# Block two's input columns in another order with VectorE's work under them, output by tiles; block three's latent norm behind the retention's norm

### What does this kernel compute?

```python
def hybrid_layer(x, w_in, ...):            # block two
    proj = x @ w_in                        # 2956 columns
    # nsa q, compressed / selected / window keys and values, gates | moba q, k, v
    # | convolution input and gate | hgrn q, f, i, g
    # four attention kinds over 256 tokens in two tiles of 128
    # convolution branch: a * sigmoid(b), causal depthwise taps of width 31,
    #   layer norm, silu, pointwise product with conv_pw_w
    # hgrn branch: gated linear attention with log_sigmoid(f), head norm, gate
    # x = layer_norm(alpha * x + concat(nsa, moba, conv, hgrn) @ w_out)
    # x = layer_norm(alpha * x + relu(x @ w_ff1)**2 @ w_ff2)

def token_mixer(u, w_in, w_ret_o, q_norm, kv_norm, w_uq, w_ukv, w_mla_o, w_out, ...):   # block three
    rq, rk, rv, rg, c_q, c_kv, k_pe, gate_ret, gate_mla = split(u @ w_in)
    y_ret = head_norm(retention(rope(rq), rope(rk), rv))
    y_ret = (silu(rg) * y_ret) @ w_ret_o
    y_mla = mla(rmsnorm(c_q, q_norm), rmsnorm(c_kv, kv_norm), rope(k_pe), w_uq, w_ukv) @ w_mla_o
    return (sigmoid(gate_ret) * y_ret + sigmoid(gate_mla) * y_mla) @ w_out
```

### What was edited?

Block two's input columns are computed in another order: convolution input and gate, hgrn q and f, then the nsa and moba columns, then hgrn i and g. VectorE does all taps, the log sums, spans and parts, the key blocks and the weighing beside these columns, in another order than before, and ScalarE the exponents. The convolution's transposes, silu and pointwise product move into the same stage. LD lies in rows 4 and 5 of MOD instead of HTY. The linear attention's products stand between units 0, 1, 2 and 5 instead of 4, 5, 6 and behind the last; its merge is split over units 3 and 4, its head norm over 6 and 7. The turns of Y are split in halves: one between the last units, two behind them, one inside the output product. In block three VectorE's work on KPE, CQ and CKV stands behind the retention's norm, and the root for it behind the first half of the gates' columns. Instructions are moved; no arithmetic is added.

```diff
-    ("x1T", [], 4), ("convw", [], 1), ("in2", [4, 3, 2, 2, 2, 2], 0), ("cmp2", [1, 1], 3), ("ada3", [2] * 5, 1), ("masked3", [2], 2),
-    ("in_tile3", [2], 4), ("ada3b", [2], 4), ("pw2", [], 1), ("mix2T", [], 4), ("out2", [3, 1], 2), ("ada3c", [1, 1], 2), ("y2T", [], 2),
+    ("x1T", [], 4), ("in2", [3, 2, 4, 3, 3, 3], 1), ("cmp2", [1, 1], 3), ("ada3", [3, 4, 6, 2, 2, 4, 2, 3], 0),
+    ("mix2T", [], 2), ("out2", [4, 1], 2), ("ada3c", [1, 1], 2), ("y2T", [], 2),
...
-        LD = shaped(HTY[:, 0:8 * S], (2, PART, S))
+        LD = shaped(MOD[:, 4:6, :].rearrange("p m d -> p (m d)"), (2, PART, S))
...
+        gated_read, gates_read, keys_read, turned_read, silu_read = (first["in2"] + n for n in (3, 5, 7, 13, 17))
+        wide_read, outputs_read = first["ada3"] + 12, first["ada3"] + 20
...
-            column_slabs(I["w_in_2"][0], [0, 512, 908, 1420, 1932, 2444, 2956])
+            column_slabs(I["w_in_2"][0], [1420, 1932, 2444])
+            column_slabs(I["w_in_2"][0], [0, 512, 908, 1420])
+            column_slabs(I["w_in_2"][0], [2444, 2956])
...
-            pool.wait_ge(mix_ready, 2)
+            pool.wait_ge(att["out_read"], n_window + n_nsa)
...
             turn(X, x1_ready)
+            pe.wait_ge(product_free, end["x1T"])
+            s = first_slab["in2"]
+            weights(s)
+            w = slot(s, KT, BANK)
+            features([col(w, 0), col(w, P)])
             pe.wait_ge(block2_params_landed, 96)
             b = bank()
             for c in range(2):
                 mm = pe.transpose(b[:, 32 * c:32 * c + CONVW], convrow[:, P * c:P * (c + 1)], ident[0:CONVW, 0:CONVW])
             close(mm)
-            pe.wait_ge(product_free, end["x1T"])
-            s = first_slab["in2"]
-            weights(s)
-            w = slot(s, KT, BANK)
-            features([col(w, 0), col(w, P)])
-            features([twice(w, 256), twice(w, 320)])
-            features([twice(w, 384)])
-            tokens(lambda k: w[:, k, 448:512], 64)
+            features([col(w, S), col(w, S + P)])
             weights(s + 1)
-            w1 = slot(s + 1, KT, 396)
-            features([twice(w1, 0)])
-            tokens(lambda k: w1[:, k, 64:140], 76)
-            features([col(w1, 140), col(w1, 268)])
-            for i in range(4):
-                weights(s + 2 + i)
-                wi = slot(s + 2 + i, KT, BANK)
-                if i < 3:
-                    features([col(wi, 0), col(wi, P)])
-                if i in (1, 2):
-                    features([col(wi, S), col(wi, S + P)])
-                if i == 3:
-                    tokens(lambda k: wi[:, k, 0:S], S)
-                if i in (0, 3):
-                    tokens(lambda k: wi[:, k, S:2 * S], S)
+            w1 = slot(s + 1, KT, BANK)
+            features([col(w1, 0), col(w1, P)])
+            features([col(w1, S), col(w1, S + P)])
+            weights(s + 2)
+            w2 = slot(s + 2, KT, BANK)
+            features([col(w2, 0), col(w2, P)])
+            features([twice(w2, 256), twice(w2, 320)])
+            features([twice(w2, 384)])
+            tokens(lambda k: w2[:, k, 448:512], 64)
+            weights(s + 3)
+            w3 = slot(s + 3, KT, 396)
+            features([twice(w3, 0)])
+            tokens(lambda k: w3[:, k, 64:140], 76)
+            features([col(w3, 140), col(w3, 268)])
+            pe.wait_ge(conv_ready, 1)
+            b = bank()
+            for a in range(NT):
+                for c in range(2):
+                    mm = pe.transpose(b[:, S * a + P * c:S * a + P * (c + 1)], CACC[:, c, P * a:P * (a + 1)], ident[:, :])
+            close(mm)
+            weights(s + 4)
+            w4 = slot(s + 4, KT, BANK)
+            features([col(w4, 0), col(w4, P)])
+            tokens(lambda k: w4[:, k, S:2 * S], S)
+            weights(s + 5)
+            w5 = slot(s + 5, KT, BANK)
+            tokens(lambda k: w5[:, k, 0:S], S)
+            pe.wait_ge(convsilu_ready, 1)
+            b = bank()
+            for c in range(2):
+                for a in range(NT):
+                    mm = pe.transpose(b[:, S * c + P * a:S * c + P * (a + 1)], CTOK[:, a, P * c:P * (c + 1)], ident[:, :])
+            close(mm)
+            tokens(lambda k: w5[:, k, S:2 * S], S)
+            pe.wait_ge(product_free, silu_read)
+            tokens(lambda k: pww[:, k, :], S, lhs=CSIL, nk=2)
...
             def between_units(i):
                 parts = row_parts("ada3", 1, i)
-                if i == 4:
+                if i == 0:
                     linear_diagonal(1)
+                if i == 1:
+                    linear_masked(1)
+                if i == 2:
+                    linear_wide(1)
                 if i == 5:
-                    linear_masked(1)
-                if i == 6:
-                    linear_wide(1)
+                    linear_outputs(1, IH, 64)
                 if i == 7:
-                    turn_convolution()
+                    pe.wait_ge(att["out_read"], n_window + n_nsa // 2)
+                    turn_half(Y, 0, 0)
                 return lambda: row_spread(parts, 1)
 
...
             pe.wait_ge(mix_ready, 2)
-            turn(Y)
+            pe.wait_ge(product_free, end["in2"])
+            for a in range(NT):
+                turn_half(Y, a, 1)
             pe.wait_ge(product_free, end["mix2T"])
-            wide_by_tile("out2")
+            weights(first_slab["out2"])
+            weights(first_slab["out2"] + 1)
+            for a in range(NT):
+                for i in range(2):
+                    if (a, i) == (0, 1):
+                        pe.wait_ge(att["out_read"], n_window + n_nsa)
+                        turn_half(Y, 1, 0)
+                        tile_one = done[0]
+                    if (a, i) == (1, 0):
+                        pe.wait_ge(product_free, tile_one)
+                    w = slot(first_slab["out2"] + i, KT, BANK)
+                    tokens(lambda k: w[:, k, :], BANK, tiles=(a,))
...
             turned()
+            read(CA[:, :, CONVW - 1:], two(product()))
             read(convw[:, :, 0:CONVW], two(product(), 32)[:, :, 0:CONVW])
+            read(CG[:, :, :], two(product()), ACT.Sigmoid)
+            read(QH[:, :, :], two(product()))
+            read(FH[:, :, :], two(product()))
+            act.wait_ge(conv_gated, 1)
+            act.wait_ge(product_free, gates_read)
+            log_sigmoid_part(HLOG[:, :, :], FH[:, :, :])
             read(Q2[:, :, :], two(product()))
             read(KCT[:, :, :], two(product()))
+            act.wait_ge(log_ready, 1)
+            act.activation(FH[:, :, :], FH[:, :, :], ACT.Sigmoid, scale=-1.0).then_inc(keep_ready, 1)
             act.wait_ge(zeros_again, 2)
             diagonal(product(), 0, 1)
             read(VS[:, :, :], two(product(), 64))
             act.activation(GN[:, :, :], b[:, :, 64:76], ACT.Sigmoid)
             read(VW[:, :, :], b[:, :, 0:64])
             read(QM[:, :, :], two(product()))
+            read(CTOK[:, :, :], two(product()))
+            key_decays()
+            query_decays()
+            part_decays()
             diagonal(product(), 2, 2)
+            root(2)
             read(VM[:, :, :], two(product()))
-            read(CA[:, :, CONVW - 1:], two(product()))
-            read(CG[:, :, :], two(product()), ACT.Sigmoid)
-            read(QH[:, :, :], two(product()))
-            read(FH[:, :, :], two(product()))
+            act.wait_ge(convln_ready, 1)
+            act.activation(CTOK[:, :, :], CTOK[:, :, :], ACT.Silu).then_inc(convsilu_ready, 1)
             read(IH[:, :, :], two(product()))
+            read(CSIL[:, :, :], two(product()))
             read(GH[:, :, :], two(product()), ACT.Sigmoid)
-            act.wait_ge(conv_gated, 1)
-            act.wait_ge(product_free, end["in2"])
-            log_sigmoid_part(HLOG[:, :, :], FH[:, :, :])
-            act.wait_ge(log_ready, 1)
-            act.activation(FH[:, :, :], FH[:, :, :], ACT.Sigmoid, scale=-1.0).then_inc(keep_ready, 1)
+            read(Y[:, :, 512:768], two(product()))
             for kv in range(2):
                 b = product()
                 act.activation(CMID[0:NCMP, kv, :], b[0:NCMP, 0:P], ACT.Gelu_apprx_tanh)
                 if i >= 1:
                     row_spread(i - 1)
                 row_parts(1)
+                if i == 0:
+                    linear_diagonal(1)
                 if i == 1:
-                    key_decays()
+                    linear_masked()
                 if i == 2:
-                    part_decays()
-                if i == 3:
-                    query_decays()
-                if i == 4:
-                    linear_diagonal(1)
+                    linear_wide()
                 if i == 5:
-                    linear_masked()
-                if i == 6:
-                    linear_wide()
+                    linear_outputs(Y[:, :, 768:], 64)
                 if i == 7:
-                    read(CTOK[:, :, :], two(product()))
+                    turned_half(0, 0)
+                    root(8)
 
```

(138 more changed lines are left out.)

### Where does the old version spend its time?

The page is one execution under the profiler, slowest core; times in us unless marked ns, Lnnn a source line. Parts: engine busy times, 40 slices in busy tenths (PEclk is TensorE's granted clock), DMA queues, the critical chain, the costliest instruction groups (busy, mean ns, idle before and its releaser), DMA issues.

```text
span 2401.1 us, 35329 instructions
## 1 busy us (share of the span) xinstructions
PE 2021.1 (84%) x14587; PEld 1110.8 (46%) x14588; DVE 469.2 (20%) x1056; ACT 385.0 (16%) x847; POOL 320.5 (13%) x149
## 2 busy tenths in 40 slices
PE   6997798668778966998879879999989899887777
PEld 5774222112212211232228766889975545544333
DVE  1043411001111100111110284110031210231001
ACT  1242111001101100111121333100011112221111
POOL 4100212222222122122220000000000000002221
PEclk9988899889889988899999978999989999989889
DMA  9765879999999799997993552755453344168995
GB/s 327 179 237 224 327 299 406 426 426 412 398 427 406 312 425 427 406 377 309 415 407 137 193 188 77 260 161 150 141 184 135 128 131 132 70 280 336 422 422 236
DMA packets 170522, 681.52 MB, mean 284 GB/s; under 512 B 15458, under 2 KB 56707, under 8 KB 125136
## 3 DMA queue, kind: packets, MB, share of 16 engines
q1 hardware_dynamic: 166400, 670.01, 71.2%
q0 software_dynamic: 4032, 10.40, 1.7%
q10 hardware_dynamic: 16, 0.02, 0.0%
HBM read 679.33 MB, written 1.06 MB: 283 GB/s over the span
## 4 chain that ended last, share of the span: by engine, by line
PE 62%; DMA 27%; DVE 6%; ACT 3%; issue 1%; POOL 1%; SPq 1%; DVEq 0%; POOLq 0%; ACTq 0%
PE ps L775 31%; DMA scr<-in_w_mlp 11%; PE ps L1163 8%; DMA spare<-in_b_mlp 7%; PE ps L1189 5%; DMA HTY<-in_w 4%; DMA MOD<-in_w_mlp 2%; PE ps L1200 2%; PE ps L812 2%; DMA ring<-in_w 1%; PE ps L1167 1%; PE ps L1131 1%; PE ps L858 1%; PE ps L1505 1%; DMA scr<-in_w_ada 1%
## 5 line engine op out<-in xcount | busy, mean ns | idle before, releaser
L1163 PE MATMUL ps<-ring,scr 128*32 128x512 f32 x2208 | 295.3, 683 | 131.6 <-POOL ring L721 130.7
L775 PE MATMUL ps<-ring,HTY 128*128 128x512 f32 (+5 forms) x960 | 326.3, 501 | 3.7 <-ACT HTY L1594 3.7
L721 POOL COPY ring<-scr 128x4096 f32<-128x4096 f32 x62 | 222.9, 3600 | 772.8 <-DMA scr<-in_w_mlp 566.7
L775 PEld LDWEIGHTS ps<-ring,HTY 128*128 128x128 f32 x960 | 174.7, 190 | 152.1 <-issue 136.0
L775 PE MATMUL ps<-HTY,ring 128*128 128x256 f32 (+1 forms) x1072 | 237.1, 384 | 1.6 <-DMA ring<-in_w_ff 0.9
L1163 PEld LDWEIGHTS ps<-ring,scr 128*32 128x32 f32 x2208 | 73.5, 121 | 347.6 <-POOL ring L721 178.4
L775 PEld LDWEIGHTS ps<-HTY,ring 128*128 128x128 f32 (+1 forms) x1072 | 204.8, 192 | 32.5 <-ACT HTY L1594 2.2
L2443 DVE TENSOR_SCALAR spare<-ps 128x256 f32<-128x256 f32 x46 | 19.5, 424 | 674.4 <-PE ps L1167 674.3
L1594 ACT ACTIVATE scr<-ps 128x512 f32<-128x512 f32 (+7 forms) x117 | 58.3, 500 | 498.1 <-PE ps L775 400.2
L775 PE MATMUL ps<-ring,scr 128*128 128x128 f32 (+1 forms) x1040 | 121.6, 280 | 1.4 <-DVE scr L2561 1.4
L775 PEld LDWEIGHTS ps<-ring,scr 128*128 128x128 f32 x1040 | 117.5, 192 | 5.2 <-issue 3.3
(11 more groups left out here) (486 smaller groups left out, 1957.7 us busy)
## 6 DMA issues: line engine op xcount, KB each, us to landing
scr<-in_w_mlp SPq DMA_DIRECT2D x94, 2048.0 KB, 25.5
ring<-in_w_mlp SPq DMA_DIRECT2D x34, 2048.0 KB, 19.8
MOD<-in_w_mlp SPq DMA_DIRECT2D x32, 2048.0 KB, 23.8
HTY<-in_w_mlp SPq DMA_DIRECT2D x32, 2048.0 KB, 21.7
ring<-in_w SPq DMA_DIRECT2D x24, 2048.0 KB, 17.4
ring<-in_w_ada SPq DMA_DIRECT2D x23, 2048.0 KB, 9.3
ring<-in_w_in SPq DMA_DIRECT2D x20, 2048.0 KB, 7.9
ring<-in_w_ff SPq DMA_DIRECT2D x16, 2048.0 KB, 9.4
```

The source lines that it names most:

```text
L721: pool.tensor_copy(m1_slabs[j], m1_arrivals[j]).then_inc(moved[j], 1)
L775: mm = pe.matmul(o, lhs(k), rhs(k), start=begin and k == 0, stop=end and k == nk - 1)
L1163: mm = pe.matmul(ps[C1 * c:C1 * (c + 1), 0, :], XG[:, 2 * j + i, :], m1_slabs[j][:, i, BANK * c:BANK * (c + 1)], start=j + i == 0, stop=False)
```

### What were the times without the change?

| what | value |
|---|---|
| time, median of 3 runs | 2400.18 us |
| the profiled execution's own time / its span | 2402.97 us / 2401.1 us |
| TensorE matmul busy | 2021.1 us (84%) |
| VectorE / ScalarE / GpSimd busy | 469.2 / 385.0 / 320.5 us |
| chain that ended last | PE 62%, DMA 27%, DVE 6%, ACT 3% |
| mean granted TensorE clock | 0.924 |

### What did the forecast say?

TensorE and VectorE were taken to set the pace in turns, VectorE limiting block two's attention stage. Gains of 16 + 9 + 1 + 6 = 32 us from 2400 gave 2368 us, 8 in 10 between 2357 and 2382.

### What happened to the run time?

The edit saved 1.5% of the run time.

The changed kernel takes 2365.03 us, the median of 4 runs (2362.63 to 2368.85), against 2399.55 us (4 runs) before. The ratio is 0.9854 with a 95% interval of 0.9836 to 0.9872, which is 34.5 us less. The profiled execution took 2368.85 us, its span is 2367.1 us.

What follows compares the result with a forecast made beforehand.

Steps and rivals of the forecast that it cites:

- the sum: Over block two's input stage, attention stage and tail and block three: gains of 16 + 9 + 1 + 6 = 32 us.
- The attention stage was to be set by TensorE's own work: Block two's attention: some 48 us of VectorE's work leaves, about 34 stays; 79 to 80 us for 95.6, gain 16.
- The work moved under the columns was to cost them little: Block two's input stage: moved TensorE work costs about 3.5 us, the 4.2 us key block wait goes; gain 1.
- The rival: Block two's input stage: ScalarE stalls at new waits, TensorE loses 30 us or more, 2405 us; no separate chance given.
- The tail was to shrink by 9 us to about 4: Behind block two's attention: most of the 13 us serial tail goes under the columns or between units; gain 9.
- Block three was to give 6 us: Block three: VectorE's latent norm, ahead of the decays TensorE waited for, moves beside gates' columns and ret_o; gain 6.

### Why was the prediction right?

The forecast was 2368 us with a range of 2357 to 2382 and came 3 us above the measured 2365.03 us; the kernel became faster, as said. The mechanisms held, but that the total is so close is partly luck: the sum was 8.7 us too small for the stages that change, and 7.8 us were lost in others.

The main cause is VectorE's load in block two's attention stage. VectorE was busy for 81.92 of 94.90 us there and for 3.06 of 96.55 us under the input columns; with 48.5 us of its work gone, the stage takes 77.30 us. When 47 us of tap instructions, whose results nobody reads, were put back into the changed kernel's units, the stage was 95.3 us again and the kernel took 2384.6 us, 19.6 more. When 29 of the 30 convolution taps, 28 us of VectorE's work, were left out of the kernel before, its stage fell from 94.9 to 78.2 us with TensorE's list unchanged. So some 28 of the 48.5 us were enough, and then TensorE itself is the limit. That run's total of 2398.4 us cannot show the gain, since the altered values gave block three ten expert passes for nine, 12.0 us more.

- **The attention stage was to be set by TensorE's own work, 79 to 80 us for 95.6, a gain of 16.** Right: 77.30 us for 94.90, a gain of 17.6. Of it 11.3 us are TensorE's gaps that closed; they had stood in the first 44.6 us of the stage, where the critical chain ran through VectorE. The other 6.3 us are nearly the same matmuls (four transposes went and four came) at a higher granted clock, 0.87 for 0.82; when the gaps came back with the extra load, so did the busy time (82.34 us at 0.80).
- **The work moved under the columns was to cost them little.** Right: 96.32 us for 96.55, with VectorE at 58.51 us and ScalarE at 28.96 us beside them. The rival was that ScalarE stalls at its new waits for VectorE and no longer frees the product banks (2405 us). It had nothing to stand on: TensorE is busy for 96.32 of the 96.32 us. The prediction booked a gain of 1 us here, 3.5 us of moved TensorE work against a wait of 4.2 us for the key blocks. The moved work took 4.0 us, which left 0.2. Another 2.5 us, which it did not book, came in the key blocks' products behind the columns: 11.25 us for 13.75, with TensorE's busy time at 9.68 us for 12.29 and a clock of 0.98 for 0.81.
- **The tail was to shrink by 9 us to about 4.** The mechanism was right and the size short: 1.6 us are left of 13.0, a gain of 11.4. With the convolution's silu, transposes and pointwise product put back there alone the kernel took 2372.9 us, 7.8 more, and the tail 7.8 us for 1.6. The other 5.2 us of the gain were not tested by themselves. The mis-sized term is what stays: of the four half turns of Y one takes 0.6 us between the last units, where four transposes of the convolution went, and one stands inside the output product, which takes 28.2 us for 27.8; only two are left in the tail.
- **Block three was to give 6 us.** Mis-sized: 9.0 us by the traces, 20.40 to 11.40 us. The wait itself was sized rightly: TensorE waited 6.2 us for VectorE's decays, and this wait is gone. What the sum left out is the low clock behind it: for the same 57 matmuls TensorE is busy for 10.67 us, 13.48 before, at a clock of 1.00 for 0.83. With this order undone alone the kernel took 2377.0 us, 12 more, and its trace has 8.8 us of that in this stretch.
- **What the low clock gives back was left out in block three and under the key blocks.** Behind a wait that goes, TensorE's own busy time fell too: by 6.3 us in the attention stage, by 2.6 us in the key blocks' products and by 2.8 us in the retention. Of these 11.7 us the prediction had about 2.3, since it took 79 to 80 us for an attention stage in which TensorE had been busy for 81.93.
- **The total hides two errors that cancel.** The stages give 40.7 us and the prediction's sum was 32; the kernel gave 34.5. 3.9 us more went to the stretch ahead of block two's columns and 3.9 us more to the one from the latent output product to the end, neither of which the change touches. In the traces of three variants of the changed kernel, with the same code in both stretches, the start of block two's columns lies at 1259.5, 1262.7 and 1257.2 us (1260.2 before, 1264.1 after), and the end, from the latent output product on, takes 332.6, 328.3 and 333.8 us (328.5 before, 332.4 after). So the same code varies between executions by as much; whether a part is caused by the new timing stays open.

### What carries over to other kernels?

When one engine is nearly full in a stage and idle in the one before, look first for work whose inputs could come earlier: reordering a projection's columns cost the matrix engine nothing here (96.32 us for 96.55, with 4.0 us of other work moved in) and opened the room. Take as the new length of the stage the other engine's busy time less a few per cent, since part of that time ran at the low clock behind the waits that go: here 77.30 us, 5% under the 81.35 us that it was busy before. Do the same for a short wait elsewhere; the one of 6.2 us in block three cost 2.8 us more than itself. Moving more than the stage needs brings little: 28 us of VectorE's work gave 16.7 us, 48.5 gave 17.6. And if an experiment leaves work out of a program with data-dependent loops, compare stages and loop counts, not totals.

### What did the hardware show?

A TensorE that is busy nearly all the time can still be granted a low clock. Windows of the changed kernel, the first three units with most of the linear attention's products (2 to 64 columns, a few with 512) and modulation products, then the other five with the rest; and, inside the first, a stretch without a gap:

```profile
1371.70:1405.98 34.28, 33.83 (x450) 28.04 (x450) 9.37 (x29) 9.74 (x37) 0.00 (x0) 0.75 0.52 188
1405.98:1449.00 43.02, 41.22 (x571) 34.23 (x571) 24.03 (x55) 21.76 (x66) 0.00 (x0) 0.97 0.74 259
```

```profile
1378.30:1401.30 23.00, 23.00 (x261) 20.68 (x257) 5.49 (x16) 7.16 (x25) 0.00 (x0) 0.78 0.43 150
```

Busy for 33.83 of 34.28 us it had 0.75, and busy for 41.22 of 43.02 us it had 0.97; busy for all of 23.00 us it had 0.78. The Trainium skill has two levels for this clock, 1.2 and 2.4 GHz ("TensorE: Matmul & The Clock Gate", Part 1, What's actually happening). The traces agree in that windows of this case read 0.50 and 1.00; by that, 0.75 and 0.78 are mixes of time at both. The 32 diagonal products show what the lower one costs; this is their line's own view, before and after, each followed by the window around it:

```profile
L942 PE MATMUL ps<-heads,HTY x32: 353/353/374, 1415.1 to 1421.7; 128*128 128x2 f32 x32
```

```profile
1415.10:1422.00 6.90, 6.90 (x33) 6.90 (x34) 6.45 (x14) 0.00 (x0) 0.00 (x0) 0.50 0.00 0
```

```profile
L953 PE MATMUL ps<-heads,MOD x32: 251/251/352, 1378.3 to 1381.9; 128*128 128x2 f32 x32
```

```profile
1378.30:1382.20 3.90, 3.90 (x37) 3.90 (x34) 0.00 (x0) 0.28 (x1) 0.00 (x0) 0.92 0.01 3
```

Before, they followed a wait of 4.8 us and had a granted clock of 0.50 and a median of 353 ns. Now they follow no such wait and have 0.92 and 251 ns.

ScalarE's table load for the convolution's silu took 1.28 us in the run with silu, transposes and pointwise product put back behind the attention. The copy ahead of the load had ended 0.02 us before it began, and the silu began 0.01 us after it. The Trainium skill gives 1283 ns for the load and about 1380 ns for a drain beside it ("ScalarE: Activation LUTs", What ACT_TABLE_LOAD costs). The load agrees; no drain of that size is seen on either side of it in this chain, and the measurement decides.
